# Factor stores on GpSimd's queue, small work of VectorE and ScalarE in another order, and three gated products before the first tile

## The diff under test

The vector of scales is loaded before the first tokens. The second late tile of tokens is asked for behind the first, before the tables' data and the last four token squares' input. The eight stores of the factor move from SyncE's queue to GpSimd's. ScalarE takes the root of the own tokens' norm after the second root of the sequence's. VectorE does the skip term's tile and three squarings of the scan's powers before the tables; before, all four first squarings stood behind the tables. TensorE runs 11 products on ones, waits for the vector of scales and for the first weight piece, and runs 3 more; the sum of the own squares comes after the first late tile.

```diff
-NWARM = 10
+NWARM = 11
...
+            sp.dma_start(SM1[:, :], a["small1"]).then_inc(s_sm1, 16)
             sp.dma_start(XFA[:, 0, 0, :], a["xfa"][0][:, 0, :]).then_inc(s_x0, 16)
-            sp.dma_start(SM1[:, :], a["small1"]).then_inc(s_sm1, 16)
...
             load_late(0)
+            load_late(1)
             load_b(0)
             for i in range(UA, CH):
                 load_tokens(i)
-            sp.wait_ge(s_gte, 1)
-            for c in range(2):
-                for r in range(NREP):
-                    sp.dma_start(gdr[c, :, r, :, :], GPT[:, c, :]).then_inc(s_gst, 16)
-            load_late(1)
             load_late(2)
             load_b(1)
             load_late(3)
...
+            pool.wait_ge(s_gte, 1)
+            for c in range(2):
+                for r in range(NREP):
+                    pool.dma_start(gdr[c, :, r, :, :], GPT[:, c, :]).then_inc(s_gst, 16)
             pool.wait_ge(s_up, UA)
...
             for i in range(UA):
                 u_evict(i)
-            norm_root(None, 0)
             for i in range(4, CH):
                 token_squares(i)
             token_root(1)
+            norm_root(None, 0)
             u_evict(4)
...
             token_recip(1)
             c_side(1)
-            table(0)
-            table(1)
+
+            def scan_powers(levels):
+                for lv in levels:
+                    cmul(XP[:, lv + 1:lv + 2], XP[:, lv:lv + 1], XP[:, lv:lv + 1], 1)
+
             dve.wait_ge(s_idn, 4)
             link(nc.vector.reduce_sum(E16[:, :], IDN[:, :].rearrange("p (b h) -> p h b", h=HG), axis=mybir.AxisListType.X))
             for q in range(CT):
                 link(ts(DD[:, q, :], E16[:, :], kv(K_DSK + q), None, ALU.mult))
-
-            def scan_powers(levels):
-                for lv in levels:
-                    cmul(XP[:, lv + 1:lv + 2], XP[:, lv:lv + 1], XP[:, lv:lv + 1], 1)
-
+            scan_powers((0, 1, 2))
+            table(0)
+            table(1)
             dve.wait_ge(s_ge, 1)
...
             turn_evict(1)
-            scan_powers((0, 1))
             ext(0)
             turn_evict(3)
-            scan_powers((2, 3))
+            scan_powers((3,))
             turn_evict(5)
...
             pe.wait_ge(s_idn, 1)
-            for i in range(NWARM):
-                mm(PS[:, 3, 0:P], ONES[:, :], ONES[:, :], start=True, stop=True)
+            def keep_warm(n):
+
+                for i in range(n):
+                    mm(PS[:, 3, 0:P], ONES[:, :], ONES[:, :], start=True, stop=True)
+
+            keep_warm(NWARM)
+            pe.wait_ge(s_sm1, 16)
+            pe.wait_ge(s_w0[0], 16)
+            keep_warm(3)
             first_u_tiles()
             pe.wait_ge(s_idn, 4)
+            u_tile(4)
             pe.wait_ge(s_s2, 1)
             own_sum(PS[:, 3, 0:N], SQN, s_own)
-            u_tile(4)
             sample_u()
```

## What the kernel has to compute

```python
xn = rms_norm(x, norm_mix)
h, gate_b_in, gate_c_in, u, gate_a, gate_s = jnp.split(xn @ w_in, SPLITS, axis=-1)
conv_y, new_conv_buf = causal_dwconv(gate_c_in * h, conv_buf, conv_a_w, conv_a_b)
z_a = (gate_b_in * conv_y) @ w_out_a
ssm_y, new_re, new_im = s5_mimo(u, s_re, s_im, log_dt, lam_re, lam_im, b_re, b_im, c_re, c_im, d_skip)
...
# in s5_mimo: 32 groups of 16 channels, 64 complex states each
abar_re = mag * jnp.cos(ang)
abar_im = mag * jnp.sin(ang)
bbar_re = coef_re[..., None] * b_re - coef_im[..., None] * b_im
bbar_im = coef_re[..., None] * b_im + coef_im[..., None] * b_re
cum_re, cum_im, h_re, h_im = lax.associative_scan(
    _complex_linear_combine, (a_re, a_im, bu_re, bu_im), axis=1)
...
x = x + (jax.nn.sigmoid(gate_a) * z_a + jax.nn.sigmoid(gate_s) * z_b) @ w_o
# then a ConvFFN, a gated input embedding and a last RMSNorm
```

## Baseline

| what | value |
|---|---|
| time, median of 2 runs | 323.72 us (323.37 to 324.07) |
| the profiled execution's own time | 326.2 us |
| its span, slowest core (core 7) | 324.2 us |
| spans of the eight cores | 319.1 to 324.2 us; core 1 322.1, core 3 321.8 |
| TensorE busy | 313.9 us (97%) |
| VectorE busy | 171.1 us (53%) |
| ScalarE busy | 84.9 us (26%) |
| GpSimd busy | 22.3 us (7%) |
| moved by DMA | 84.56 MB, mean 261 GB/s |
| mean granted clock of TensorE, core 7 | 0.984 |

### One profiled run, no edit

One profiled execution on the slowest core, in us unless ns is written; L12 is line 12 of the kernel. 1 busy time (PEld: TensorE's weight loads), 2 busy tenths in 40 slices (PEclk: granted clock), 3 DMA queues, 4 the chain that ended last, 5 costly groups with the idle time before them and its releaser, 6 DMA issues.

```text
span 324.2 us, 6282 instructions; the slowest of 8 cores (319.1 to 324.2 us)
## 1 busy us (share of the span) xinstructions
PE 313.9 (97%) x2553; PEld 274.5 (85%) x2553; DVE 171.1 (53%) x530; ACT 84.9 (26%) x180; POOL 22.3 (7%) x43
## 2 busy tenths in 40 slices
PE   7999959999999999999999999999999999999994
PEld 6444414449999999999999999999999999999994
DVE  3886897597888999302230346445544550000554
ACT  3317840103335000014020432212221230000724
POOL 1000020214500500000000000000000000000000
PEclk9999996999999999999999999999999999999997
DMA  7999869919999999997888887888888898894001
GB/s 175 333 320 313 311 160 274 318 52 331 359 209 178 351 353 332 324 318 248 291 293 291 294 274 285 287 311 294 291 289 295 283 304 293 291 303 138 0 3 65
DMA packets 26636, 84.56 MB, mean 261 GB/s; under 512 B 3424, under 2 KB 5408, under 8 KB 26608
## 3 DMA queue, kind: packets, MB, share of 16 engines
q1 hardware_dynamic: 24864, 80.09, 75.4%
q0 software_dynamic: 1296, 3.55, 4.6%
q10 hardware_dynamic: 448, 0.53, 0.5%
HBM read 82.48 MB, written 1.67 MB: 260 GB/s over the span
## 4 chain that ended last, share of the span: by engine, by line
PE 82%; DMA 8%; SPq 6%; ACT 2%; DVE 1%; issue 1%; ACTq 0%
PE PS L1243 68%; PE PS L1269 7%; DMA XT<-xt 6%; SPq L481 3%; PE PS L1418 2%; DMA XFB<-xfb 2%; SPq L445 1%; PE PS L1295 1%; SPq L444 1%; ACT XNF L579 1%; PE PS L1464 1%; PE PS L1319 1%; SPq L453 1%; PE PS L1467 1%; PE PS L1528 0%
## 5 line engine op out<-in xcount | busy, mean ns | idle before, releaser
L1243 PE MATMUL PS<-XNF,RAW 128*128 128x131 f32 (+2 forms) x1280 | 147.7, 276 | 0.0
L1243 PEld LDWEIGHTS PS<-XNF,RAW 128*128 128x128 f32 x1280 | 145.2, 190 | 1.9 <-issue 1.6
L1243 PE MATMUL PS<-GU,RAW 128*128 128x129 f32 x352 | 39.5, 275 | 0.0
L1243 PEld LDWEIGHTS PS<-GU,RAW 128*128 128x128 f32 x352 | 39.4, 192 | 0.0
L1269 PE MATMUL PS<-RAW,XFB 128*128 128x512 f32 x64 | 30.8, 639 | 4.1 <-DMA XFB<-xfb 4.1
L1269 PEld LDWEIGHTS PS<-RAW,XFB 128*128 128x128 f32 x64 | 12.8, 205 | 20.7 <-issue 15.8
L1261 PE MATMUL PS<-RAW,XFA 128*128 128x512 f32 x64 | 29.7, 625 | 0.7 <-ACT RAW L579 0.7
L1144 DVE TENSOR_TENSOR XO<-PS,XO 128x262 f32<-128x262 f32 (+1 forms) x8 | 3.4, 429 | 45.1 <-PE PS L1243 44.9
L1261 PEld LDWEIGHTS PS<-RAW,XFA 128*128 128x128 f32 x64 | 12.7, 201 | 16.4 <-issue 15.5
L1172 DVE TENSOR_TENSOR AE<-PS,RS 128x1 f32<-128x1 f32 x22 | 3.5, 158 | 32.6 <-PE PS L1243 32.6
L579 ACT ACTIVATE CFV<-AE,SM 128x131 f32<-128x131 f32 x22 | 10.9, 497 | 36.1 <-DVE AE L1173 35.9
(11 more groups left out here) (235 smaller groups left out, 315.4 us busy)
## 6 DMA issues: line engine op xcount, KB each, us to landing
RAW<-w SPq DMA_DIRECT2D x124, 512.0 KB, 5.3
XT<-xt SPq DMA_DIRECT2D x8, 512.0 KB, 12.0
XFB<-xfb SPq DMA_DIRECT2D x4, 512.0 KB, 11.3
RAW<-bt SPq DMA_DIRECT2D x4, 512.0 KB, 15.5
RAW<-gdr POOLq DMA_DIRECT2D x4, 512.0 KB, 13.6
RAW<-w SPq DMA_DIRECT2D x7, 256.0 KB, 7.6
XFA<-xfa SPq DMA_DIRECT2D x7, 256.0 KB, 7.6
XO<-xown SPq DMA_DIRECT2D x1, 532.0 KB, 10.9
```

What stands on the lines that cost most here:

```text
L1243: return mm(o, RAW[h % NR][:, w], x, start=first, stop=last, **chk)
```

## Expected

TensorE, busy 97% of the slowest core's span, was taken as the bound. Core 7 gains 6.8 us less 1 to 2, to about 318.7; core 1, about 321.6 less roughly 1, sets 320.3 us, range 317.3 to 322.8.

## On the chip

Slower: a run takes 1.1% more time than it did.

The changed kernel is slower. Its median is 327.63 us (11 runs) against 323.67 us (10 runs) for the kernel before. The ratio is 1.0108, with a 95% interval of 1.0092 to 1.0124: about 3.5 us.

The account below looks back on a forecast made before the run.

Parts of the forecast that it names:

- The stores and the late tile: Core 7, late tile asked for some 15 us earlier, stores on GpSimd's queue: 4.06 us wait plus 2.73 us gained, 6.8 us.
- The tables: VectorE's tables on core 7 still begin at 59.92 and end at 75.09 us, within 2 us; squarings fill 4.83 us idleness.
- What TensorE gives back: At the tables TensorE's transposes wait for VectorE's copies, which gives back 1 to 2 us of core 7's gain.
- The slowest core: Core 1, with less to gain (only 0.5 us wait for the late tile), comes to about 320.3 us and sets the time.
- The way to a slower result: Stores and late tiles crowd the last tokens; norms, factors' second half and both tables slide 5 us or more: 325 us.
- The gate: Gated products partly fill TensorE's 2.4 us wait on core 1 for the first scaled weights: 1 us gain, by estimate.

## Afterwards

### Why the prediction was wrong

The main cause of the loss: VectorE's two tables begin 5.0 us later, at 63.5 instead of 58.5 us in the median of the cores. The drive of the states (TensorE's products with these tables) and eight of the fourteen weight buffers wait for them. They are late because two orders changed together with the loads: the root for the own tokens' norm now comes behind the squares of the last four tokens, and VectorE's small work (the skip term's tile and three squarings of the scan's powers, 5.2 us) stands ahead of the tables. TensorE was 2.8 us ahead at the products in front of the transposes, waits there and begins the drive at 85.8 us instead of 84.2. With the norm's order alone put back the time fell from 1.0108 of the kernel before to 0.995, with the small work alone put back to 0.996, with both to 0.9908. In that last kernel, with all the new loads and stores, the tables began at 56.6 us: the two orders cost 6.9 us there. And the kernel before with only the two orders changed took 0.9974: it takes both the orders and the loads, stores and gated products to make the loss.

The late drive is about half of the 3.5 us. The other half is that single cores come later still than the median one; the profiled one had waited for weights near 110 us, as the point on the slowest core tells.

- **The stores and the late tile: right.** The forecast was that the waits for the second late tile vanish, 4.06 us on core 7 and 2.73 us of halved clock behind it. Both are gone: sixteen passes without a wait, in 7.13 us. Core 7 was 4.3 us ahead behind the late tiles and not 6.8, as its first four tiles ended 2.4 us later than before.
- **The tables: the step that failed.** It was said that they begin at the same time within 2 us, as the small work fills 4.83 us of idle time. They began 5.0 us later in the median, 5.7 us on core 7. It went wrong in three places. The 4.83 us were core 7's, other cores had from 1.2 to 3.4 us; and they were a wait for data that the moved stores bring sooner (by 1.9 us where the tables still wait for them, with both orders put back). With the small work put back alone no core waited for the data any more, so in the changed kernel nothing was left to fill. The norm's order was given no price at all: its 3.2 us of work on VectorE, which with the old order is done ahead of the last tokens' root, now stands behind that root, and so does the small work. The first table begins 16.9 us behind the root; with the norm's order put back it is 13.5, with the small work put back 11.7. And that root itself came 2.8 us later: with the second late tile asked for behind the last tokens again, 1.8 us of it went away, so most of it is the early tile, which stands ahead of the tokens in the queue.
- **What TensorE gives back: the second step that failed.** It was sized at 1 to 2 us on core 7. There it was 3.7 us, and the drive began at 87.0 us, 0.7 us sooner than before, where some 5 us of gain were forecast. In the median of the cores it was 4.4 us: from 2.8 us ahead to 1.6 us behind. On four of the cores one wait for VectorE's copies took 2.7 to 2.8 us.
- **The slowest core: the right question, with the wrong answer.** It was said that core 1, with least to gain, would set the time, at 320.3 us. Core 1 was the slowest in five of nine runs of the changed kernel, but not for want of gain: a core can also lose alone. In the profiled run it waited 3.8 us for one weight piece at 110 us, ran at half clock behind it (0.52 of full speed), and lost 7.1 us between the drive and the read-out. In those nine runs the slowest core's span is 325.6 us in the mean and the median core's 322.6, 3.0 us apart; in 12 and 26 runs of the kernel before, at other times, 322.4 and 321.0, 323.2 and 321.6, 1.4 and 1.5 us apart. So the median core lost 1.0 to 1.6 us and the slowest 2.4 to 3.2. The four kernels with both the small work ahead of the tables and the stores on GpSimd's queue all had waits for weights behind 90 us, up to 3.8, 1.9, 3.1 and 3.2 us on one core; the four others had none. In the four others the piece that core 1 waited for landed at most 22.1 us behind the start of the drive on any core, where core 1 got it at 28.7 and needed it at 25.1. With the small work behind the tables, as before the change, TensorE begins the drive at least 10.2 us behind the second table's end, with it ahead from 6.2 us on, and the weights are asked for from that end on. That the DMA engines move only some 180 GB/s then doesn't set the changed kernel apart: before, core 1 had 184 GB/s from 100 to 105 us and no wait. What the stores' queue adds is not shown: with only the orders changed the lead was as short (20.9 us in the median, 21.6 in the changed kernel) and no core waited, in one profiled run.
- **The way to a slower result: named, and too cheap.** It was stated that crowded tokens could delay norms and tables by 5 us or more. The tables did slide by 5.0 us and the root by 2.8. But with both orders put back the root was as late and the tables were not: the crowding did harm only through the orders that the change itself makes, and these were not priced. That the slide came out at the 5 us named is luck. The price named was 325 us; the kernel before times the ratio is 327.2.
- **The gate.** TensorE's wait for the vector of scales and the first weights, with three products behind it, was given 1 us of gain. Without it the kernel took 326.64 and 328.6 us, so that it is neither the cause of the loss nor a gain that shows.

### What to carry to other kernels

Moving work "into idle time" is priced on every core and at the end of the chain that the idle time belongs to: ask what the same change does to the wait that made it idle. Here one part of the change (earlier stores) shortened the idle time that another part was to fill, and a third part (the norm behind the last tokens) put 3.2 us of work on the very chain that was now the longest, and used up the rest. And time that one engine spends may also be the time in which loads for another land: the 4.0 us that came back at the drive were taken from the weights' lead. Changes that are each good, 0.9974 and 0.9908, were 1.0108 together; so run the parts alone, and both halves, before trusting their sum.

### What the runs showed of the hardware

The early tile and GpSimd's stores are on two queues, and yet the last tokens come 2.8 us later; with the tile behind the tokens again and the stores still on GpSimd's queue it is 1.0 us. The Trainium skill ("DMA: Bandwidth & Descriptors", "Queues, rings and completion order") says that each DMA engine takes turns between the queues it has work for, so a second queue shares the same engines. The remaining 1.0 us would fit it, but no run here isolates it.

In the stretch from 105 to 110 us core 1's DMA engines were busy all the time (share 1.06) and moved 180 GB/s; ten microseconds later, also fully busy, 393 GB/s. A busy share near 1 therefore doesn't say that the bytes are flowing. In the first stretch GpSimd's loads of the response tiles (TO) are under way, 32 to 256 KB each, the largest 20.7 us from issue to landing. In the kernel before, these loads go with the same low rate: 184 GB/s at a share of 1.03 from 100 to 105 us. The 512 KB weight pieces asked for between 84 and 115 us took 26.6 us in the median, in the kernel before, on the same core and in the same stretch, 14.6 us. They land in the order in which they are asked for, so that this time holds the wait behind the pieces ahead.
